# Seven products in place of eight for the first FFN's gate and up, with GpSimd making the weights' sums and upper parts

## The chip, the cores and the metric

One Trainium2 chip, the same program on all 8 cores. The metric is device microseconds of the slowest core, the median of several runs.

## The reference

One step of a one-layer streaming encoder. What matters here is its first sub-layer and that everything else follows it:

```python
def swiglu_ffn(x, g, w_gate, w_up, w_down):
    h = rmsnorm(x, g)
    return (jax.nn.silu(h @ w_gate) * (h @ w_up)) @ w_down

x = x + 0.5 * swiglu_ffn(x, lp['ffn1_norm'], lp['ffn1_w_gate'], lp['ffn1_w_up'], lp['ffn1_w_down'])
```

D_MODEL is 1024, D_FF 2816, all in fp32. Behind it come one projection with two mixers (band attention and a gated delta rule), cross attention, and a second FFN.

## The kernel before

Each core computes all T = 1040 tokens (1024 of the prompt and 16 sampled ones) of the first FFN and of the keys and values, as four blocks of BLK = 260 tokens, and after that only its own share. Activations lie as features on 128 partitions by tokens: `x1`, `xh`, `xl` have KD = 8 chunks of 128 features.

fp32 products are made of three passes of a faster type: a weight tile w is split in `w_hi` (rounded to fp32r) and `w_lo` = w - w_hi, an activation likewise, and `three_passes` (L289) sums hi*hi, hi*lo and lo*hi in PSUM. Each matmul loads a 128x128 tile of weights and streams 260 tokens.

`FirstFfn` (L428) has TURNS = 11 turns, each for two chunks of 128 hidden features. A turn has six units of weights (128x1024): gate 0, up 0, gate 1, up 1 and two of the down product. `product` computes one unit for one block: 8 chunks by 3 passes, 24 matmuls; 16 of them are 384 matmuls a turn. The down part has 4 blocks by 8 chunks, each 2 by 3 matmuls, 192 a turn. PSUM is a ring of 6 banks. Two banks serve the sums of the norms.

- SP (`weights_sync`, L303) loads units into RAW = 2 buffers `w_raw`; a buffer is free when its unit is split. Then come the `plain` weights of the later stages.
- GpSimd (`weights_split`, L323) makes `w_hi` (L334, an addition of zero) and `w_lo` (L337) of each unit in one of PART = 3 places, free when TensorE has done the unit before in it. It makes one product of two instructions for each unit and waits for TensorE in between.
- ScalarE makes `gate` = silu (L496), VectorE `hid` = up * gate (L505), the same rounded as `h_hi` (L506), and `h_lo` = hid - h_hi (L509). VectorE adds each down product to `x1` (L546).
- Ahead of the first turn, `FirstNorm` (L369) computes the norm: squares on ScalarE (L198), a sum over chunks on VectorE (L206), the sum over partitions on TensorE (L215), logarithm and exponential on ScalarE (L264, L267), scaling on VectorE (L274), and the split in `xh` (ScalarE, L281) and `xl` (VectorE, L287). The first turn runs three units block by block as the blocks come out of this. `norm2`, for the next stage, runs between the last down products.

`Projections` then makes keys and values with the same splitting of units, and its `gpsimd` (L700) issues the loads of `mem`, `mask` and `bias`, for which the attention waits. The order on each engine is the program's; nothing is planned at run time.

```python
for u in range(NSPLIT):
    s = u % PART
    pool.wait_ge(k.raw_landed[u % RAW], 16 * (u // RAW + 1))
    if u >= PART:
        pool.wait_ge(k.dense_done, unit_done(u - PART))
```

## Time and profile before

| what | us |
|---|---|
| runs (median; lowest, highest of 3) | 1584.54 (1584.12, 1765.25) |
| span of the profiled execution, slowest core (6) | 1583.2 |
| spans of the other cores | 1570.6 to 1580.3 |
| TensorE busy | 1492.8 |
| GpSimd busy, VectorE busy, ScalarE busy | 407.1, 634.1, 228.6 |

The span runs from the first to the last instruction of the slowest core; the run's own time lies 1.3 us above it by the median. PE is TensorE's matmuls, PEld its weight loads, DVE VectorE, ACT ScalarE, POOL GpSimd, SP the queue of the loads. L296 is the matmul line of `three_passes`.

### The profile page before, as it was taken

The numbers are of one execution on the slowest core, as the hardware profiler recorded it, in microseconds if no ns is written. First come the engines' busy times: TensorE is split into PE (matmuls) and PEld (weight loads), VectorE is DVE, ScalarE is ACT, GpSimd is POOL, SyncE is SP. The second block draws the span as 40 slices with busy tenths as digits, with TensorE's granted clock in tenths as the row PEclk, the third lists the DMA queues.
The fourth block names the chain that finished last, engine by engine and source line by source line (L and its number), as shares of the span: only waits on it lengthen the run. The fifth ranks groups of instructions, "written<-read, shape, count | busy, mean of one in ns | idle before, by whom it ended". The sixth has DMA issues, their size and how long they took to land.

```text
span 1583.2 us, 27064 instructions; the slowest of 8 cores (1570.6 to 1583.2 us)
## 1 busy us (share of the span) xinstructions
PE 1492.8 (94%) x11893; PEld 1442.1 (91%) x11893; DVE 634.1 (40%) x1248; ACT 228.6 (14%) x482; POOL 407.1 (26%) x215
## 2 busy tenths in 40 slices
PE   2899999999999999999989999799999998889997
PEld 2899999999999999999979997668899998879997
DVE  6762443424344342433495912732336442221001
ACT  2400000000000000000131211353212111121001
POOL 4143434253333425333333551300202000000000
PEclk9999999999999999999999999899999998899999
DMA  6011111111111111111101114924200003946783
GB/s 189 14 53 55 42 53 41 41 54 41 54 50 45 41 41 54 41 54 54 41 27 41 41 67 178 326 82 121 86 6 18 31 1 115 303 154 225 265 270 134
DMA packets 43140, 140.54 MB, mean 89 GB/s; under 512 B 4640, under 2 KB 11872, under 8 KB 41872
## 3 DMA queue, kind: packets, MB, share of 16 engines
q1 hardware_dynamic: 36848, 122.33, 23.7%
q0 software_dynamic: 2096, 11.39, 2.1%
q10 hardware_dynamic: 4080, 5.08, 0.9%
q8 instruction: 95, 1.56, 0.4%
q14 instruction: 21, 0.17, 0.0%
...
## 4 chain that ended last, share of the span: by engine, by line
PE 86%; DVE 7%; DMA 3%; ACT 1%; issue 1%; POOL 1%; DVEq 0%; ACTq 0%
PE psum L296 53%; PE psum L354 13%; PE psum L1416 3%; PE psum L1964 3%; PE psum L1428 2%; DVE tmp L274 2%; PE psum L684 2%; PE psum L582 2%; DVE partial L206 1%; DMA bias<-bias_in 1%; PE psum L1438 1%; DMA plain<-plain_units 1%; POOL bias L713 1%; DMA x<-xt 1%; PE psum L985 1%
## 5 line engine op out<-in xcount | busy, mean ns | idle before, releaser
L334 POOL TENSOR_TENSOR w_hi<-w_raw,zero 128x1024 fp32r<-128x1024 f32 x82 | 157.3, 1918 | 568.0 <-PE psum L296 555.4
L296 PE MATMUL psum<-xh,w_hi 128*128 128x260 f32 (+1 forms) x1728 | 247.9, 286 | 18.9 <-DVE xl L287 17.5
L296 PE MATMUL psum<-xl,w_hi 128*128 128x260 f32 (+1 forms) x1728 | 245.7, 285 | 0.0
L296 PEld LDWEIGHTS psum<-xh,w_hi 128*128 128x128 f32 x1728 | 226.2, 190 | 21.0 <-DVE xl L287 18.9
L296 PE MATMUL psum<-xh,w_lo 128*128 128x260 f32 (+1 forms) x1728 | 244.0, 283 | 0.0
L296 PEld LDWEIGHTS psum<-xl,w_hi 128*128 128x128 f32 x1728 | 225.4, 190 | 0.0
L296 PEld LDWEIGHTS psum<-xh,w_lo 128*128 128x128 f32 x1728 | 223.3, 188 | 0.0
L337 POOL TENSOR_TENSOR w_lo<-w_raw,w_hi 128x1024 fp32r<-128x1024 f32 x82 | 201.1, 2452 | 6.4
L546 DVE SCALAR_TENSOR_TENSOR x<-psum,x 128x260 f32<-128x260 f32 x352 | 145.8, 426 | 81.8 <-PE psum L296 81.8
L505 DVE TENSOR_TENSOR hid<-psum,gate 128x260 f32<-128x260 f32 x88 | 37.7, 429 | 350.7 <-PE psum L296 350.4
L296 PE MATMUL psum<-h_hi,w_hi 128*128 128x260 f32 x704 | 142.4, 284 | 0.6 <-DVE x L546 0.6
L296 PE MATMUL psum<-h_hi,w_lo 128*128 128x260 f32 x704 | 142.1, 283 | 0.0
L296 PE MATMUL psum<-h_lo,w_hi 128*128 128x260 f32 x704 | 141.6, 282 | 0.0
L496 ACT ACTIVATE gate<-psum 128x260 f32<-128x260 f32 x88 | 33.9, 387 | 669.2 <-PE psum L296 668.1
L296 PEld LDWEIGHTS psum<-h_hi,w_hi 128*128 128x128 f32 x704 | 108.9, 189 | 1.0 <-DVE x L546 0.9
L296 PEld LDWEIGHTS psum<-h_lo,w_hi 128*128 128x128 f32 x704 | 108.9, 189 | 0.0
L296 PEld LDWEIGHTS psum<-h_hi,w_lo 128*128 128x128 f32 x704 | 108.1, 188 | 0.0
L354 PE MATMUL psum<-h_f,plain 128*128 128x144 f32 x704 | 89.9, 286 | 1.3 <-DVE h_f L255 1.3
L354 PEld LDWEIGHTS psum<-h_f,plain 128*128 128x128 f32 x704 | 87.8, 190 | 1.5 <-issue 1.5
L509 DVE TENSOR_TENSOR h_lo<-hid,h_hi 128x260 fp32r<-128x260 f32 x88 | 73.0, 829 | 9.1
L354 PE MATMUL psum<-tmp,plain 128*128 128x144 f32 (+1 forms) x448 | 61.4, 297 | 2.8 <-DMA plain<-plain_units 2.7
L354 PEld LDWEIGHTS psum<-tmp,plain 128*128 128x128 f32 x448 | 59.5, 199 | 3.5 <-issue 3.2
(337 smaller groups left out, 1586.4 us busy)
## 6 DMA issues: line engine op xcount, KB each, us to landing
...
```

The lines of the kernel that those rows point to most:

```text
L274: m = dve.scalar_tensor_tensor(out=self.tmp[n % len(self.tmp)][:, c, 0:w], in0=self.x[:, c, self.at(n)], scalar=self.k.gains[:, g:g + 1], ...
L296: mm = pe.matmul(out, wl if part == 2 else wh, xl if part == 1 else xh, start=(part == 0 and i == 0), stop=(part == 2 and i == last))
L334: pool.tensor_tensor(k.w_hi[s][:, :], k.w_raw[u % RAW][:, :], k.zero[:, 0:1].to_broadcast([P, D]), ALU.add)\
L337: pool.tensor_tensor(k.w_lo[s][:, :], k.w_raw[u % RAW][:, :], k.w_hi[s][:, :].bitcast(F32), ALU.subtract)\
L354: mm = pe.matmul(out, k.plain[q % PLAIN][:, (place + c) * P:(place + c + 1) * P], xs(c), start=(c == 0), stop=(c == n - 1))
L496: act.activation(k.gate[:, blk(n)], k.ps[j % RING][:, 0:BLK], ACT.Silu).then_inc(k.gate_made, 1)
L505: dve.tensor_tensor(hid, up, g, ALU.mult).then_inc(k.hid_made, 1)
L509: dve.tensor_tensor(k.h_lo[:, c, blk(n)], hid, k.h_hi[:, c, blk(n)].bitcast(F32), ALU.subtract).then_inc(k.h_ready, 1)
L546: dve.scalar_tensor_tensor(out=x, in0=k.ps[j % RING][:, 0:BLK], scalar=0.5, in1=x, op0=ALU.mult, op1=ALU.add).then_inc(k.x_added, 1)
L582: mm = pe.matmul(bank[:, toks], k.mem[:, c, toks], k.plain[q % PLAIN][:, c * P:(c + 1) * P], start=(c == 0), stop=(c == KD - 1))
L1416: mm = pe.matmul(out, nt[:, j, :], self.halves(x[:, j * n:(j + 1) * n], l)[:, :, 0, :], start=True, stop=True)
L1964: mm = pe.matmul(tail_bank(k, d, 5), k.plain[q % PLAIN][:, d * P:(d + 1) * P], k.hid2[:, i % 2, :], start=(i == 0 and d % 3 == 0), stop=(i ...
```

## The change

Gate and up of one chunk of 128 hidden features, for two blocks of tokens, are read as a product of 2x2 blocks: rows gate and up, the inner dimension in two halves of 512, columns the two blocks of a side (SIDES = 2 sides, blocks 0, 1 and 2, 3). Instead of eight half products (128x512 by 512x260) it takes seven (Winograd's form) with sums of weights and of activations as operands. 22 pairs (p), two a turn, each have 7 products by 2 sides, 12 matmuls each: 168 matmuls for 192. The down product keeps its 192 matmuls a turn in another order.

- Weights come in halves of 128x512 (RAWS = 6 raw buffers, SLOTS = 5 places for hi and lo). In the first FFN half w lies in place w mod 5 and may be written when both sides have used half w - 5: the places of S2 and S1 of a turn's second pair come free with the products S3 and S4 of its first, those of a turn's first pair with the first and the second half of the down products before it. For each pair GpSimd makes four sums (`add_weights`) ahead of the third product's operand, then hi and lo of seven halves; for the down units hi and lo of four halves a turn.
- The activations' sums (T1 to T4) and their hi and lo parts are made once, before and during pair 0, by VectorE and ScalarE (7 kinds by 2 sides, 128x1040 each), and stay.
- The seven results are recombined: ScalarE copies the first (`copy_p1`), VectorE adds PSUM to it four times for each side (`u2`, `c22` twice, `c12`, `c21`), ScalarE makes silu of `c11` from PSUM and of `c12` in SBUF, VectorE multiplies (`hidden`), ScalarE rounds to `h_hi` (`upper`), VectorE subtracts (`lower`). The multiplication and the subtraction now each read two tiles of SBUF.
- TensorE's sum of squares in the first norm is made of 8 fp32 matmuls a block over the squares themselves, with no sum on VectorE. x is loaded in halves of chunks.
- The load of most of `masks` moves behind the dense stage, on GpSimd's queue in front of `mem`. Buffers are placed anew, some semaphores are shared.

```diff
-RAW, PART = 2, 3
...
+RAWS, SLOTS, LEAD = 6, 5, 4
+KINDS = 7
+K_A11, K_A12, K_S2, K_S1, K_S3, K_S4, K_A22 = range(KINDS)
...
+FIRST_ORDER = [(j, z) for z in range(SIDES) for j in range(5)] + [(j, z) for j in (5, 6) for z in range(SIDES)]
+ORDER = [(j, z) for j in range(KINDS) for z in range(SIDES)]
+READY = {1: 1, 3: 2, 0: 3, 2: 4}
+GATED_ORDER = [(s, z) for s in ("p1", "c11", "c12") for z in range(SIDES)] + [("hi", n) for n in READY]
+FIRST_GATED = [("p1", 0), ("c11", 0), ("p1", 1), ("c11", 1)] + GATED_ORDER[4:]
...
+def down_order(t):
+    if t == TURNS - 1:
+        return [(n, d) for n in range(NBLK) for d in range(KD)]
+    return [(n, KH * h + d) for h in range(2) for n in (1, 3, 0, 2) for d in range(KH)]
+def down_bank(t, i):
+    return (i + 4) % RING if t == TURNS - 1 else 2 + i % RING
...
+def half_done(w):
+    if w >= H_KV:
+        return unit_done(U_KV + (w - H_KV) // 2)
+    t, r = divmod(w, HALVES_TURN)
+    if r < 2 * KINDS:
+        return strassen_job(2 * t + r // KINDS, r % KINDS, 1) + 1
+    if t == TURNS - 1:
+        return PER_TURN * (t + 1)
+    return PER_TURN * t + GATED + DOWN // 2 * (1 + (r - 2 * KINDS) // 2)
...
+def raw_free(k, eng, r):
+    if r < R_KV and r % RAWS_TURN < 8:
+        p, m = 2 * (r // RAWS_TURN) + r % RAWS_TURN // 4, r % 4
+        if m == 0:
+            eng.wait_ge(k.w_added, 4 * p + 4)
+            return
+        eng.wait_ge(k.half_split, pair_half(p, (None, K_S4, K_S3, K_A22)[m]) + 1)
+        return
+    eng.wait_ge(k.half_split, (H_KV + r - R_KV if r >= R_KV else HALVES_TURN * (r // RAWS_TURN) + 2 * KINDS + r % RAWS_TURN - 8) + 1)
...
+def upper_half(k, pool, w):
+    t, r = divmod(w, HALVES_TURN)
+    half_free(k, pool, w)
+    if r >= 2 * KINDS:
+        raw_there(k, pool, half_raw(w))
+    else:
+        p, j = 2 * t + r // KINDS, r % KINDS
+        if j in (K_A11, K_A12, K_A22):
+            raw_there(k, pool, pair_raw(p, {K_A11: 0, K_A12: 1, K_A22: 3}[j]))
+        else:
+            pool.wait_ge(k.w_added, 4 * p + {K_S2: 2, K_S1: 2, K_S4: 3, K_S3: 4}[j])
+    pool.tensor_tensor(k.w_hi[PLACES[w]][:, :], half_fp32(k, w)[:, :], k.zero[:, 0:1].to_broadcast([P, HALF]), ALU.add).then_inc(k.half_hi, 1)
+def add_weights(k, pool, p):
+    w = pair_half(p, K_S2)
+    r11, r12, r21, r22 = (k.w_raw[pair_raw(p, m) % RAWS][:, :] for m in range(4))
+    s1, s2 = k.w_sum[PLACES[w + 1]][:, :], k.w_sum[PLACES[w]][:, :]
+    for m in range(4):
+        raw_there(k, pool, pair_raw(p, m))
+    for v in (w, w + 1):
+        half_free(k, pool, v)
+    pool.tensor_tensor(s1, r21, r22, ALU.add).then_inc(k.w_added, 1)
+    pool.wait_ge(k.w_added, 4 * p + 1)
+    pool.tensor_tensor(s2, s1, r11, ALU.subtract).then_inc(k.w_added, 1)
+    pool.wait_ge(k.w_added, 4 * p + 2)
+    pool.wait_ge(k.half_split, w)
+    pool.tensor_tensor(r12, r12, s2, ALU.subtract).then_inc(k.w_added, 1)
+    pool.tensor_tensor(r21, r11, r21, ALU.subtract).then_inc(k.w_added, 1)
+    pool.wait_ge(k.w_added, 4 * p + 4)
+def lower_half(k, pool, w):
+    pool.wait_ge(k.half_hi, w + 1)
+    pool.tensor_tensor(k.w_lo[PLACES[w]][:, :], half_fp32(k, w)[:, :], k.w_hi[PLACES[w]][:, :].bitcast(F32), ALU.subtract)\
+        .then_inc(k.half_split, 1)
...
-    for u in range(NSPLIT):
-        s = u % PART
-        pool.wait_ge(k.raw_landed[u % RAW], 16 * (u // RAW + 1))
-        if u >= PART:
-            pool.wait_ge(k.dense_done, unit_done(u - PART))
-        pool.tensor_tensor(k.w_hi[s][:, :], k.w_raw[u % RAW][:, :], k.zero[:, 0:1].to_broadcast([P, D]), ALU.add)\
-            .then_inc(k.unit_hi, 1)
-        pool.wait_ge(k.unit_hi, u + 1)
-        pool.tensor_tensor(k.w_lo[s][:, :], k.w_raw[u % RAW][:, :], k.w_hi[s][:, :].bitcast(F32), ALU.subtract)\
-            .then_inc(k.unit_split, 1)
-        if u == U_KV:
+    for w in range(H_KV):
+        t, r = divmod(w, HALVES_TURN)
+        if r < 2 * KINDS and r % KINDS == K_S2:
+            add_weights(k, pool, 2 * t + r // KINDS)
+        upper_half(k, pool, w)
+        lower_half(k, pool, w)
+    for w in range(H_KV, H_ALL):
+        half_free(k, pool, w)
+        raw_there(k, pool, half_raw(w))
+        pool.tensor_tensor(k.w_hi[PLACES[w]][:, :], k.w_raw[half_raw(w) % RAWS][:, :], k.zero[:, 0:1].to_broadcast([P, HALF]), ALU.add)\
+            .then_inc(k.half_hi, 1)
+        lower_half(k, pool, w)
+        if w == H_KV + 1:
             k.norm2.lower(pool, 0)
...
+    def terms(self, dve, z):
+        k = self.k
+        t1, t2, t4 = (k.x_sum[z][t][:] for t in (T1, T2, T4))
+        dve.wait_ge(k.chunks_scaled, KD * (2 * z + 2))
+        dve.tensor_tensor(t1, k.b12[z][:], k.left[:, 0:KH, :], ALU.subtract).then_inc(k.t_added, 1)
+        dve.wait_ge(k.t_added, 4 * z + 1)
+        dve.tensor_tensor(t2, k.x_sum[z][B22][:], t1, ALU.subtract).then_inc(k.t_added, 1)
+        dve.wait_ge(k.t_added, 4 * z + 2)
+        dve.tensor_tensor(t4, k.left[:, KH:KD, :], t2, ALU.subtract).then_inc(k.t_added, 1)
+    def term3(self, dve, z):
+        k = self.k
+        dve.tensor_tensor(k.x_sum[z][T3][:], k.x_sum[z][B22][:], k.b12[z][:], ALU.subtract).then_inc(k.t_added, 1)
...
+            w = pair_half(p, j)
+            pe.wait_ge(k.half_split, w + 1)
+            if p == 0:
+                pe.wait_ge(k.x_split, SPLIT_ORDER.index((z, j)) + 1)
+            if j == K_A11:
+                if p and p % 2 == 0:
+                    pe.wait_ge(k.x_added, DOWN * (p // 2 - 1) + DOWN)
+                elif p:
+                    pe.wait_ge(k.gated, gated_no(p - 1, "c11", z))
+            elif j == K_A12:
+                pe.wait_ge(k.gated, gated_no(p, "p1", z))
+            elif j == K_S2 and p:
+                pe.wait_ge(k.combined, combined_no(p - 1, "u2", z))
+            elif j == K_S1 and p:
+                pe.wait_ge(k.combined, combined_no(p - 1, "c12", z))
+            elif j == K_S3 and p:
+                pe.wait_ge(k.combined, combined_no(p - 1, "c21", z))
+            elif j == K_S4:
+                pe.wait_ge(k.combined, combined_no(p, "c22_half", z))
+            elif j == K_A22:
+                pe.wait_ge(k.combined, combined_no(p, "c22", z))
+            s, out = PLACES[w], k.ps[2 * (0, 0, 1, 2, 3, 2, 3)[j] + z][:, 0:BLK]
+            first, last = j not in (K_A12, K_S4, K_A22), KH - 1
+            for part in range(3):
+                for c in range(KH):
+                    cols = slice(c * P, c * P + P)
+                    mm = pe.matmul(out, (k.w_lo if part == 2 else k.w_hi)[s][:, cols],
+                                   (k.bl if part == 1 else k.bh)[z][j][:, c, :],
+                                   start=(first and part == 0 and c == 0), stop=(part == 2 and c == last),
+                                   skip_group_check=True)
+            mm.then_inc(k.dense_done, 1)
...
+    def copy_p1(self, act, p, z):
+        k = self.k
+        act.wait_ge(k.dense_done, strassen_job(p, K_A11, z) + 1)
+        if p:
+            act.wait_ge(k.hid_made, NBLK * (p - 1) + READY[2 * z])
+        act.activation(k.u2[z][:, :], k.ps[z][:, 0:BLK], ACT.Copy).then_inc(k.gated, 1)
+    def gate11(self, act, p, z):
+        k = self.k
+        act.wait_ge(k.dense_done, strassen_job(p, K_A12, z) + 1)
+        if p:
+            act.wait_ge(k.h_ready, NBLK * (p - 1) + READY[2 * z])
+        act.activation(k.g11[z][:, :], k.ps[z][:, 0:BLK], ACT.Silu).then_inc(k.gated, 1)
...
+    def upper(self, act, p, n):
+        k = self.k
+        act.wait_ge(k.hid_made, NBLK * p + READY[n])
+        act.activation(k.h_hi[:, p % 2, blk(n)], (k.c22 if n % 2 else k.g11)[n // 2][:, :], ACT.Copy).then_inc(k.gated, 1)
...
+    def add_u2(self, dve, p, z):
+        k = self.k
+        dve.wait_ge(k.dense_done, strassen_job(p, K_S2, z) + 1)
+        dve.wait_ge(k.gated, gated_no(p, "p1", z))
+        dve.tensor_tensor(k.u2[z][:, :], k.ps[2 + z][:, 0:BLK], k.u2[z][:, :], ALU.add).then_inc(k.combined, 1)
...
+    def hidden(self, dve, p, n):
+        k, z = self.k, n // 2
+        if n % 2:
+            dve.wait_ge(k.gated, gated_no(p, "c12", z))
+            dve.wait_ge(k.combined, combined_no(p, "c22", z))
+            out, other = k.c22[z][:, :], k.c12[z][:, :]
+        else:
+            dve.wait_ge(k.gated, gated_no(p, "c11", z))
+            dve.wait_ge(k.combined, combined_no(p, "c21", z))
+            out, other = k.g11[z][:, :], k.u2[z][:, :]
+        dve.tensor_tensor(out, out, other, ALU.mult).then_inc(k.hid_made, 1)
...
+            for p in (2 * t, 2 * t + 1):
+                if p:
+                    for step in (self.add_u2, self.start_c22, self.add_c22):
+                        for z in range(SIDES):
+                            step(dve, p, z)
+                for z in range(SIDES):
+                    self.add_c12(dve, p, z)
+                for z in range(SIDES):
+                    self.hidden(dve, p, 2 * z + 1)
+                self.add_c21(dve, p, 0)
+                self.hidden(dve, p, 0)
+                self.lower(dve, p, 1)
+                self.lower(dve, p, 3)
+                self.add_c21(dve, p, 1)
+                self.hidden(dve, p, 2)
+                self.lower(dve, p, 0)
+                self.lower(dve, p, 2)
...
+        pool.dma_start(k.masks[:, :], k.masks_in[:, P:]).then_inc(k.masks_loaded, 16)
         pool.dma_start(k.mem[:], k.memt).then_inc(k.mem_loaded, 16)
```

VectorE's list ahead of the first turn is, in order: scale block 0 (8 instructions), lower B11, B21, scale block 1, T1, T2, T4, lower T2, T1, T3 and its lower, scale block 2, lower B11, B21 of side 1, one `u2`, scale block 3, T1, T2, T4, lower T2, T1, T3 and its lower, then the recombinations of pair 0 with lower B22 and T4 of both sides among them.

## Rows read from the trace of the kernel before

**Rows 1.** The page, busy time of each engine.

```profile
PE 1492.8 (94%) x11893; PEld 1442.1 (91%) x11893; DVE 634.1 (40%) x1248; ACT 228.6 (14%) x482; POOL 407.1 (26%) x215
```

**Rows 2.** The chain that ended last in order of time: start, us, what.

```profile
65.36 721.89 PE psum L296 x6024
...
983.25 21.27 DMA bias<-bias_in
```

**Rows 3.** Windows, one turn: us, busy (count) of PE, PEld, DVE, ACT, POOL, clock.

```profile
387.81:456.80 68.99, 68.99 (x578) 68.99 (x578) 26.00 (x57) 3.10 (x8) 25.83 (x12) 1.00 0.14 47
```

**Rows 4.** Groups of GpSimd's instructions by form: busy us, mean ns.

```profile
L713 POOL TENSOR_TENSOR bias<-bias,mask 128x640 f32<-128x640 f32 x8 | 12.0, 1532 | 0.0
...
L1492 POOL TENSOR_TENSOR mt<-nt,masks 128x512 f32<-128x512 f32 x8 | 10.1, 1268 | 120.3 <-DVE nt L1610 120.3
```

**Rows 5.** Timeline of GpSimd at the head of a turn.

```profile
318.82 1.89 POOL L334 TENSOR_TENSOR w_hi<-w_raw,zero 128x1024 fp32r<-128x1024 f32 x1 [18.64 <-PE psum L296]
320.79 2.39 POOL L337 TENSOR_TENSOR w_lo<-w_raw,w_hi 128x1024 fp32r<-128x1024 f32 x1
323.13 1.89 POOL L334 TENSOR_TENSOR w_hi<-w_raw,zero 128x1024 fp32r<-128x1024 f32 x1
```

**Rows 6.** One line's instructions (L546, L509): duration ns min/median/max.

```profile
L546 DVE SCALAR_TENSOR_TENSOR x<-psum,x x352: 408/428/431, 90.8 to 806.4; 128x260 f32<-128x260 f32 x176
...
L509 DVE TENSOR_TENSOR h_lo<-hid,h_hi x88: 429/717/1589, 57.8 to 779.5; 128x260 fp32r<-128x260 f32 x88
```

**Rows 7.** Timeline, 341.7 to 344 us, VectorE beside GpSimd.

```profile
341.77 1.89 POOL L334 TENSOR_TENSOR w_hi<-w_raw,zero 128x1024 fp32r<-128x1024 f32 x1 [7.11 <-PE psum L296]
...
342.53 1.42 DVE L509 TENSOR_TENSOR h_lo<-hid,h_hi 128x260 fp32r<-128x260 f32 x1
...
343.75 2.47 POOL L337 TENSOR_TENSOR w_lo<-w_raw,w_hi 128x1024 fp32r<-128x1024 f32 x1
```

**Rows 8.** Timeline in the first norm, GpSimd and VectorE.

```profile
15.43 2.35 POOL L337 TENSOR_TENSOR w_lo<-w_raw,w_hi 128x1024 fp32r<-128x1024 f32 x1
16.00 1.93 DVE L274 SCALAR_TENSOR_TENSOR tmp<-x,gains,rinv 128x130 f32<-128x130 f32 x1
17.73 1.94 POOL L334 TENSOR_TENSOR w_hi<-w_raw,zero 128x1024 fp32r<-128x1024 f32 x1
17.85 1.98 DVE L274 SCALAR_TENSOR_TENSOR tmp<-x,gains,rinv 128x130 f32<-128x130 f32 x1
```

**Rows 9.** Timeline, the first norm and the end of turn 0.

```profile
11.00 1.07 ACT L198 ACTIVATE squares<-x 128x1040 f32<-128x1040 f32 x1 [8.96 <-DMA x<-xt]
29.40 2.46 DVE L287 TENSOR_TENSOR xl<-tmp,xh 128x1040 fp32r<-128x1040 f32 x2
45.35 1.23 PE L215 MATMUL psum<-partial,ones 128*128 128x260 f32 x2 [2.40 <-DVE partial L206]
58.24 3.29 DVE L274 SCALAR_TENSOR_TENSOR tmp<-x,gains,rinv 128x260 f32<-128x260 f32 x8
111.82 1.89 POOL L334 TENSOR_TENSOR w_hi<-w_raw,zero 128x1024 fp32r<-128x1024 f32 x1 [18.64 <-PE psum L296]
```

**Rows 10.** Timeline, the last down products and the next stage's first ones.

```profile
806.13 1.11 PE L296 MATMUL psum<-xh,w_hi 128*128 128x260 f32 x8
```

**Rows 11.** Windows with a pause of TensorE and behind one; PEclk is the third last column.

```profile
43.05:45.30 2.25, 0.00 (x0) 0.00 (x0) 2.25 (x2) 2.23 (x2) 0.00 (x0) 0.97 0.00 0
45.30:52.00 6.70, 5.66 (x22) 4.92 (x23) 6.64 (x10) 3.66 (x5) 0.00 (x0) 0.50 0.01 2
803.40:804.80 1.40, 0.00 (x0) 0.00 (x0) 1.40 (x2) 0.00 (x0) 1.40 (x1) 1.00 0.00 0
804.90:808.30 3.40, 3.40 (x27) 3.34 (x28) 2.52 (x7) 2.71 (x3) 2.65 (x2) 1.00 0.02 5
1002.20:1004.80 2.60, 0.00 (x0) 0.01 (x1) 2.60 (x9) 0.21 (x1) 0.00 (x0) 0.91 0.95 318
1004.80:1007.70 2.90, 2.88 (x12) 2.90 (x13) 2.87 (x5) 0.00 (x0) 2.88 (x4) 0.50 0.99 329
```

More of the change, by code:

```diff
@@ L186, in wait @@
     def wait(self, eng, signal, n):
-        eng.wait_ge(signal, self.before + n)
+        first = NBLK if any(signal is s for s in self.k.first_too) else 0
+        eng.wait_ge(signal, first + self.before + n)
     def at(self, n):
@@ L380, in scalar @@
         act.preload_act_table_set("natural_log_exp_and_others")
+        norm = self.norm
         act.wait_ge(k.loaded, 1)
[L383 to L394 removed]
@@ new lines, in scalar @@
+        norm.square(act, 0)
+        norm.root(act, 0)
+        norm.square(act, 1)
+        norm.upper(act, 0, B11)
+        norm.upper(act, 0, B21)
+        norm.root(act, 1)
+        norm.square(act, 2)
+        norm.upper(act, 0, T2)
+        norm.upper(act, 0, T1)
+        self.copy_p1(act, 0, 0)
+        norm.root(act, 2)
+        norm.square(act, 3)
+        norm.upper(act, 0, T3)
+        norm.root(act, 3)
+        norm.upper(act, 1, B11)
+        norm.upper(act, 1, B21)
+        self.gate11(act, 0, 0)
```

595 lines of the change are left out of this document (378 added, 217 removed).

## The prediction

> **What bounds the kernel now.** I read the page first: TensorE is busy 94% of the span, every other engine under half of it [rows 1]. The chain of waits says where: one piece of 6024 matmuls of L296 in 721.89 us without a break, the first FFN [rows 2], so a matmul of 260 columns costs 0.1198 us there. The window of one turn agrees: 68.99 us, TensorE busy through all of it at full clock, VectorE 26.0, GpSimd 25.8, ScalarE 3.1 us [rows 3]; 576 x 0.1198 is 69.0. A turn is worth what its matmuls are, and the question for the change is whether it stays so.
>
> **What goes.** 22 pairs lose 24 of 192 matmuls each: 528 x 0.1198 = 63.3 us, 5.75 a turn, which would leave turns of 63.3 us (528 matmuls). A product (12 matmuls) is 1.44 us, a pair 20.1, a down product 0.72.
>
> **What GpSimd gets.** Two-input instructions take 1.27 us for 512 columns and 1.53 for 640 [rows 4], 2.39 for 1024 [rows 5]: 2.1 to 2.2 ns a column and 0.2 at the start. The upper part takes 1.89 for 1024 [rows 5]; for 512, which no row shows, between half of it (0.95) and 1.27, and I take 1.03 (1.69/2 plus the 0.2). From start to start, hi to lo is 0.08 longer than hi alone, and lo to the next hi 0.05 shorter than lo (1.97 and 2.34 in [rows 5]). So a half costs 1.11 + 1.22 = 2.33 us, four sums 5.3 (two or three wait for the one before), a pair 7 x 2.33 + 5.3 = 21.6 against TensorE's 20.1, and a turn 43.2 + 4 x 2.33 = 52.5 of 63.3 us (before: 25.8). GpSimd doesn't bound a turn, but it does bound the pairs, and it never rests during them.
>
> **What that does to VectorE.** An instruction of VectorE with PSUM among its inputs takes 0.43 us whatever GpSimd does (408 to 431 ns in 352 cases, [rows 6]). The subtraction with two SBUF inputs takes 0.43 alone, but up to 1.59 [rows 6]. [Rows 7] show why: the one at 342.53 ends at 343.95, 0.29 behind GpSimd's `w_hi` (end 343.66), and GpSimd's next one takes 2.47 where it takes 2.39 undisturbed. In [rows 8] GpSimd runs without a pause: the scale at 16.00 ends at 17.93, behind `w_lo` (17.78), the next at 19.83, behind `w_hi` (19.67). So VectorE gets one such instruction for each of GpSimd's, between two of them. Before, 8 such instructions stand in a turn and GpSimd is mostly idle. After, there are 16 (a multiplication and a subtraction for each of 4 blocks, twice), and GpSimd is at work where they stand: each costs about 1.35 us (1.03 or 1.27 of GpSimd's, 0.05 to 0.15 of its start, my mean over sums and halves) in place of 0.43.
>
> The Trainium skill ("SBUF — State Buffer", section "SBUF: two separate sides") says that the two engines' shared port pair is held for a whole instruction and the other engine fully blocks. The trace agrees for VectorE. By that rule GpSimd would also lose VectorE's whole 0.43 us for each, where [rows 7] show 0.08; that is the third rival.
>
> **Walk through a steady turn** (0.06 us for a semaphore, 0.31 from a product's last issue to its reader, 0.39 and 0.42 for ScalarE's copies and silus).
> - Head: A11 waits for the last `x_added`, 0.31 + 0.43 + 0.06 = **0.8**. A11 and A12 cover 5.75 us. GpSimd's sums wait for the last down product too (S1's place), then 5.2 + 2.4 for hi and lo of S2: ready at 7.7, wanted at 6.3, **1.4**.
> - Between the pairs: count from the start of product A22, side 0. TensorE has four products (5.75 us) before A12 wants the banks that `copy_p1` has read. VectorE: `c12` of side 1 at 0.3 to 0.7, the first `hidden` slips through by 1.3, `hidden` 3 at 2.7, `c21` 3.1, `hidden` 0 at 4.1, two `lower` at 5.6 and 7.0, `c21` 7.4, `hidden` 2 at 8.5. Then ScalarE, in its order, `upper` 2 and the copy: 9.4. Pause of TensorE **3.65**. Without the waits for GpSimd the same list ends at about 4 us, and nothing stands still. The second pair's S2 is late then only by what is hidden behind this pause.
> - Before the down products: two products (2.9 us) cover the list to the first `lower`: `c12` 0.7, `hidden` 1.4 and 2.6, `c21` 2.9, `hidden` 4.0, `lower` 5.3. **2.4**.
> - The seventh down product waits for the first `x_added`, behind one `hidden` and two `lower`: **0.5**.
> Sum 8.75 against 5.75 saved: a turn of 72.0 us, 3.0 longer than before. Ten turns: +30.
>
> **The clock.** Pauses of such length have shown a price: after 2.25 us without a matmul the granted clock is 0.50 for 6.7 us, after 2.6 us again 0.50, while the pause of 1.4 us at 803.4 leaves it at 1.00 [rows 11]. A stretch of 3.4 us at 1.2 GHz in place of 2.4 costs 1.7 us. Per turn two pauses are over 2.3 us. Bounds: none (0) and two of 6.8 us (6.8 a turn). I take one of 3.4 us, 1.7 a turn, as the gaps are filled between: **+19**.
>
> **The start.** Before, turn 0 ends at 111.8 [rows 9]. After: squares at 11 us as before, 8 fp32 matmuls of 0.45 to 0.9 us (two records in 1.23, cold, [rows 9]) in place of the 3.9 us sum, scaling from about 17 us. VectorE's list up to the last term's lower part of side 1 is 32 scales of 0.41 (3.29 for 8), 18 instructions of 128x1040 at 1.23 [rows 9], one addition: 35.7 us, so 52.5 if nothing blocked. GpSimd is busy with the first seven halves and four sums meanwhile (and waits for TensorE in between); I add 12 (bounds 0 and 20, ten to fifteen boundaries of about 1 us): 64 to 65. TensorE then has six more products with waits on `c22` and T4, pair 0 ends at 79.5, with 168 of 528 matmuls done; 360 more are 43.1, with the 6.5 of pauses 129. **+17**.
>
> **The end of it.** The last down product ended at 806.1 [rows 10], 4.3 behind the 11th turn's grid for the sums of the second norm; that stays, and the last turn's other order of banks adds **2**. Keys and values take halves: 4.66 us for 11.5 of matmuls, hidden. The load of `masks` (0.33 MB) now stands in front of `mem`, `mask` and `bias` on GpSimd's queue, and the chain waits for `bias` (21.27 us, [rows 2]): 0.55 to issue and 1.5 to move, **+2**. The last stages don't change; RAWS loads of 256 KB have over 6 us each.
>
> **Sum.** 17 + 30 + 2 + 19 + 2 = +70 on the span of 1583.2, 1653; the runs' median lies 1.3 above the span: **1655 us**. About 2% (1553 to 1616) is what a measurement can tell from no change.
>
> **The rivals.**
> 1. *Cover holds (the other side).* If GpSimd is idle at the joints, or its short instructions let VectorE in more often than once each, the chains end in time. Then a turn is 63.3 + 0.8 + 1.4 + 1.3 for S2 of the second pair = 66.9, the start -2, the sum -2 - 21 + 2 + 2 and 0 for the clock: **1565**. It decides where a joint's list takes under 5.75 us, that is under 0.85 us for each instruction with two SBUF inputs. If GpSimd also has the sums early, turns are 64.1 and the time is **1538**, faster by over 2%. For it: GpSimd has 10.8 us of slack a turn. Against: that slack lies in the down products, where places are full, not in the pairs (21.6 against 20.1).
> 2. *The clock falls at both pauses* for 6.8 us each, as at 45.3: 5.1 a turn more, **1711**. For it, the rows; against, the busy stretches on both sides, as the 6.8 us followed two pauses close together.
> 3. *GpSimd loses 0.43 us for each of VectorE's*: 16 a turn make 6.9 in place of 1.3. Part is hidden in the down products, some 1.7 reach TensorE: +19, **1673**. That the rows show 0.08 speaks against it.
>
> **Numbers.** Forecast 0.52, rival 1 0.27 (0.08 of it the faster form), rival 2 0.10, rival 3 0.11. Range 1590 to 1705: it leaves out rival 2 and most of rival 1, while the forecast's own bounds (clock 0 to two falls, start 0 to 20, GpSimd's upper part 0.95 to 1.27 us, which moves a turn by -0.4 to +1.9) lie inside. Faster 0.08, same 0.20 (rival 1 and a thin tail of the forecast), slower 0.72.
>
> **What would show it.** Turns of 72 to 75 us in the windows, TensorE idle some 9 us in each. `hidden` and `lower` with means over 1 us, the recombining additions at 0.43. GpSimd near 53 to 56 us a turn. Two pauses a turn, before A12 of the second pair (released by `copy_p1`) and before the first down product (by `h_lo`), the granted clock below 1 behind some. Wrong: turns under 69 us; means of `hidden` under 0.8; pauses released by `w_lo` of GpSimd alone, which would make GpSimd the bound by itself.

## The result, and the profile after

The changed kernel takes 1684.89 us (median of 4 runs, 1674.64 to 1812.79) against 1584.33 us before: a ratio of 1.058, 95% interval 1.056 to 1.060. The ratio leaves out the runs in which cores of one die show a lower clock than the others and the time is longer (1692.97 and 1812.79 us, before 1765.25). The forecast was 1655 us, in a range of 1590 to 1705, with slower at 0.72. The profiled execution took 1674.64 us, with a span of 1672.7 on core 6 (the other cores 1659.5 to 1671.9), against 1583.2 before. So the forecast's sum of +70 on the span has to be held against +89.5.

The page of the changed kernel, busy time of each engine, the granted clock in 40 slices, and the shares of the chain that ended last by engine and by line:

```profile
PE 1488.4 (89%) x11419; PEld 1427.6 (85%) x11419; DVE 771.8 (46%) x1384; ACT 284.9 (17%) x622; POOL 722.5 (43%) x600
...
PEclk8789999999999999999989999989999998999999
...
PE 55%; POOL 29%; DVE 7%; DMA 3%; issue 3%; ACT 1%; POOLq 0%; SPq 0%; DVEq 0%; ACTq 0%
PE psum L404 22%; PE psum L564 12%; POOL w_lo L515 12%; POOL w_hi L490 10%; PE psum L1814 3%; PE psum L2364 3%; PE psum L1826 2%; PE psum L1081 2%; PE psum L980 2%; POOL w_sum L502 2%; POOL w_raw L508 2%; POOL w_sum L504 2%; PE psum L709 2%; POOL w_raw L507 2%; DMA bias<-bias_in 1%
```

TensorE has fewer matmuls in a longer span, 89% busy for 94%, and the first FFN's one unbroken piece of matmuls [rows 2] is gone. The page gives GpSimd 29% of the chain; a part of that rests on a wait that it names wrongly, as shown below. The windows of the changed kernel say where the time is: the stretch to the end of turn 0, one steady turn, two short stretches in it behind TensorE's long pauses, and the last turn (us, busy and count of PE, PEld, DVE, ACT, POOL, then the granted clock, DMA share and GB/s):

```profile
0.00:140.00 140.00, 94.69 (x592) 89.02 (x592) 90.95 (x126) 35.53 (x52) 66.26 (x61) 0.83 0.24 67
...
440.30:515.40 75.10, 67.30 (x528) 66.56 (x528) 38.38 (x68) 7.93 (x20) 52.85 (x45) 0.95 0.15 43
468.80:472.90 4.10, 4.09 (x22) 4.10 (x23) 1.75 (x2) 0.53 (x2) 3.94 (x5) 0.61 0.16 58
490.00:493.30 3.30, 3.23 (x15) 3.26 (x16) 3.05 (x5) 0.42 (x1) 2.21 (x2) 0.53 0.27 79
...
815.60:898.60 83.00, 69.76 (x538) 68.51 (x539) 47.85 (x79) 17.72 (x28) 57.58 (x46) 0.94 0.16 45
```

A turn is 75.1 us where it was 68.99 [rows 3]. VectorE went from 26.0 us in 57 instructions to 38.4 in 68, GpSimd from 25.8 to 52.9. Turn 0 ends at 140.0 (before 112.1), the last turn takes 83.0 (before 73.7), and the last down product's sum ends at 898.6 (before 806.8). That places the difference: start +27.9, nine turns +54.6, last turn +9.3, everything behind it -2.3; together +89.5.

Which waits make up TensorE's idle time in the steady turn (the view of waits, 440.3 to 515.4: us in total, times, longest):

```profile
PE psum L709 <- ACT u L752: 3.6, 1, 3.6
PE psum L404 <- POOL w_lo L515: 2.3, 1, 2.3
PE psum L709 <- POOL w_lo L515: 1.4, 1, 1.4
PE psum L709 <- DVE x L944: 0.6, 1, 0.6
```

These are four of the five places of the prediction's walk through a turn. The pause of 3.6 is the one between the pairs, released by `copy_p1` on ScalarE, which stands behind VectorE's list. The one of 2.3 is ahead of the down products, and there the view names the wrong engine. It puts the wait down to the `w_lo` that ended at 489.7 us, the last of the turn's four down halves, but the first down product needs only the first two, made by 484.7. What came last was VectorE's first `h_lo`:

```profile
488.49 2.67 DVE L875 TENSOR_TENSOR h_lo<-c,h_hi 128x260 fp32r<-128x260 f32 x2
...
490.07 0.66 PE L404 MATMUL psum<-h_hi,w_hi 128*128 128x260 f32 x2 [2.27 <-POOL w_lo L515]
```

The run with filled pauses, below, names `h_lo` there, and with one-input instructions the pause is gone while GpSimd works on as before. The ones of 1.4 (for S2) and 0.6 (for the last `x_added`) are at the turn's head, its first products. Instructions in the same turn, by group (busy us, mean ns):

```profile
L515 POOL TENSOR_TENSOR w_lo<-w_raw,w_hi 128x512 fp32r<-128x512 f32 x14 | 18.3, 1308 | 1.1
...
L490 POOL TENSOR_TENSOR w_hi<-w_raw,zero 128x512 fp32r<-128x512 f32 x14 | 14.9, 1067 | 11.2 <-PE psum L404 11.2
...
L875 DVE TENSOR_TENSOR h_lo<-c,h_hi 128x260 fp32r<-128x260 f32 x4 | 5.6, 1434 | 0.0
...
L870 DVE TENSOR_TENSOR c<-c,c 128x260 f32<-128x260 f32 x4 | 4.4, 1129 | 0.0
...
L870 DVE TENSOR_TENSOR g<-g,u 128x260 f32<-128x260 f32 x4 | 3.7, 919 | 0.4
L875 DVE TENSOR_TENSOR h_lo<-g,h_hi 128x260 fp32r<-128x260 f32 x4 | 3.5, 905 | 0.1
...
L829 DVE TENSOR_TENSOR u<-psum,u 128x260 f32<-128x260 f32 x4 | 1.7, 429 | 15.6 <-PE psum L709 15.6
```

All are tiles of 260 columns on VectorE. With PSUM among the inputs one takes 429 ns as before [rows 6]; with two inputs in SBUF 905 to 1434. Why, the timeline between the pairs shows. VectorE (start, us, what):

```profile
466.97 0.97 DVE L870 TENSOR_TENSOR g<-g,u 128x260 f32<-128x260 f32 x1
467.86 2.69 DVE L875 TENSOR_TENSOR h_lo<-g,h_hi 128x260 fp32r<-128x260 f32 x2
```

and GpSimd in the same stretch:

```profile
466.20 1.44 POOL L508 TENSOR_TENSOR w_raw<-w_raw,w_raw 128x512 f32<-128x512 f32 x1
467.72 1.11 POOL L490 TENSOR_TENSOR w_hi<-w_sum,zero 128x512 fp32r<-128x512 f32 x1
468.91 1.36 POOL L515 TENSOR_TENSOR w_lo<-w_sum,w_hi 128x512 fp32r<-128x512 f32 x1
```

GpSimd's three end at 467.64, 468.83 and 470.27; VectorE's end at 467.94 and (the second of the two) 470.55, each 0.3 us behind one of them. VectorE gets one such instruction for each of GpSimd's, as in [rows 7, 8]. These rows show the pattern; the one-input run shows that it is the cause.

### The profile page after: what moved, and what is told of

The parts are those of the page before. It is cut to its first block, busy times and chain, and to the rows that moved or that the text cites. A ratio compares the mean times of both kernels' runs of the same rounds, so it can differ in the third digit from the quotient of the medians.

```text
span 1672.7 us, 27703 instructions; the slowest of 8 cores (1659.5 to 1672.7 us)
## 1 busy us (share of the span) xinstructions
PE 1488.4 (89%) x11419; PEld 1427.6 (85%) x11419; DVE 771.8 (46%) x1384; ACT 284.9 (17%) x622; POOL 722.5 (43%) x600
## 4 chain that ended last, share of the span: by engine, by line
PE 55%; POOL 29%; DVE 7%; DMA 3%; issue 3%; ACT 1%; POOLq 0%; SPq 0%; DVEq 0%; ACTq 0%
PE psum L404 22%; PE psum L564 12%; POOL w_lo L515 12%; POOL w_hi L490 10%; PE psum L1814 3%; PE psum L2364 3%; PE psum L1826 2%; PE psum L1081 2%; PE psum L980 2%; POOL w_sum L502 2%; POOL w_raw L508 2%; POOL w_sum L504 2%; PE psum L709 2%; POOL w_raw L507 2%; DMA bias<-bias_in 1%
## 5 line engine op out<-in xcount | busy, mean ns | idle before, releaser
L709 PE MATMUL psum<-bh,w_hi 128*128 128x260 f32 x1232 | 209.2, 293 | 83.5 <-ACT u L752 39.0
L515 POOL TENSOR_TENSOR w_lo<-w_raw,w_hi 128x512 fp32r<-128x512 f32 x186 | 251.1, 1350 | 14.6
L709 PEld LDWEIGHTS psum<-bh,w_hi 128*128 128x128 f32 x1232 | 176.4, 197 | 90.7 <-issue 75.2
L490 POOL TENSOR_TENSOR w_hi<-w_raw,zero 128x512 fp32r<-128x512 f32 x154 | 165.6, 1075 | 153.4 <-PE psum L404 114.1
L709 PE MATMUL psum<-bh,w_lo 128*128 128x260 f32 x1232 | 206.9, 292 | 0.0
L709 PE MATMUL psum<-bl,w_hi 128*128 128x260 f32 x1232 | 205.7, 290 | 0.0
L709 PEld LDWEIGHTS psum<-bh,w_lo 128*128 128x128 f32 x1232 | 178.2, 199 | 0.0
L709 PEld LDWEIGHTS psum<-bl,w_hi 128*128 128x128 f32 x1232 | 176.4, 197 | 0.0
L829 DVE TENSOR_TENSOR u<-psum,u 128x260 f32<-128x260 f32 x44 | 18.9, 429 | 160.2 <-PE psum L709 160.2
L502 POOL TENSOR_TENSOR w_sum<-w_raw,w_raw 128x512 f32<-128x512 f32 x22 | 30.1, 1368 | 100.3 <-PE psum L404 92.0
L534 POOL TENSOR_TENSOR w_hi<-w_raw,zero 128x512 fp32r<-128x512 f32 x32 | 40.0, 1250 | 71.0 <-PE psum L404 65.4
## 6 DMA issues: line engine op xcount, KB each, us to landing
bias<-bias_in POOLq DMA_DIRECT2D x2, 1280.0 KB, 22.1
```

The costliest lines, as they stand in the source:

```text
L490: pool.tensor_tensor(k.w_hi[PLACES[w]][:, :], half_fp32(k, w)[:, :], k.zero[:, 0:1].to_broadcast([P, HALF]), ALU.add).then_inc(k.half_hi, 1)
L502: pool.tensor_tensor(s1, r21, r22, ALU.add).then_inc(k.w_added, 1)
L515: pool.tensor_tensor(k.w_lo[PLACES[w]][:, :], half_fp32(k, w)[:, :], k.w_hi[PLACES[w]][:, :].bitcast(F32), ALU.subtract)\
L534: pool.tensor_tensor(k.w_hi[PLACES[w]][:, :], k.w_raw[half_raw(w) % RAWS][:, :], k.zero[:, 0:1].to_broadcast([P, HALF]), ALU.add)\
L709: mm = pe.matmul(out, (k.w_lo if part == 2 else k.w_hi)[s][:, cols], (k.bl if part == 1 else k.bh)[z][j][:, c, :], start=(first and part = ...
```

## The experiments

**One input in place of two.** Sixteen multiplications and subtractions a turn become a VectorE instruction of the same size with one input; so the product of gate and up and the lower parts of the hidden values are left out.

```diff
-        dve.tensor_tensor(out, out, other, ALU.mult).then_inc(k.hid_made, 1)
+        dve.tensor_reduce(out, other.rearrange("p (n o) -> p n o", o=1), AX_X, ALU.add).then_inc(k.hid_made, 1)
...
-        dve.tensor_tensor(k.h_lo[:, p % 2, blk(n)], (k.c22 if n % 2 else k.g11)[n // 2][:, :],
-                          k.h_hi[:, p % 2, blk(n)].bitcast(F32), ALU.subtract).then_inc(k.h_ready, 1)
+        dve.tensor_reduce(k.h_lo[:, p % 2, blk(n)], (k.c22 if n % 2 else k.g11)[n // 2][:, :].rearrange("p (n o) -> p n o", o=1),
+                          AX_X, ALU.add).then_inc(k.h_ready, 1)
```

> VectorE's `hidden` and `lower` of the first FFN are replaced by a one-input instruction of the same 260 columns (a sum over one element), so the multiplication and the subtraction are left out; count, order and waits stay. Theory (VectorE's two-input instructions wait for GpSimd's): each takes about 0.4 us, both long pauses of a turn (3.55 and 2.27 us) go, the granted clock stays 1.00 through the turns, and a turn falls from 75.1 to 66 to 68 us, with 0.6 and 1.35 at its head left and 1 to 2 us of waiting for `w_lo` in the second pair; about 1600 us in all. Rival A (the recombination's list through VectorE and ScalarE is too long by itself): the pauses shrink by less than half, a turn over 71. Rival B (GpSimd can't supply the pairs): the pauses stay, released by `w_lo` of GpSimd, a turn over 73.

1592.85 us, beside 1585.5 for the kernel before on that chip. Its groups in a steady turn, and the window of that turn:

```profile
L875 DVE TENSOR_REDUCE h_lo<-g 128x260 fp32r<-128x260 f32 x4 | 1.7, 420 | 0.3 <-ACT h_hi L769 0.3
L870 DVE TENSOR_REDUCE c<-c 128x260 f32<-128x260 f32 x4 | 1.7, 419 | 0.3 <-ACT c L764 0.3
```

```profile
400.20:467.90 67.70, 64.27 (x528) 63.50 (x528) 27.85 (x69) 7.93 (x20) 51.42 (x45) 1.00 0.15 48
```

GpSimd works as much as before (51.4 us), and yet these instructions take 0.42 us. The pause of 3.55 between the pairs and the one ahead of the down products are gone, and the clock stays at 1.00: 7.4 us of a turn hang on the second SBUF input. What is left over 63.3 (528 matmuls) is the head (0.61 and 1.35) and a wait of 1.50 for S2 of the second pair, which GpSimd makes late and which the pause of 3.55 had hidden.

**GpSimd without its sums.** Each sum on one column; S1 and S2 use a raw half, so the sums of the weights are left out.

```diff
-    pool.tensor_tensor(s1, r21, r22, ALU.add).then_inc(k.w_added, 1)
+    pool.tensor_tensor(s1[:, 0:1], r21[:, 0:1], r22[:, 0:1], ALU.add).then_inc(k.w_added, 1)
```

> GpSimd's four sums of weights for each pair are made on 1 column instead of 512, and the upper and lower parts of S1 and S2 are taken from a raw half: the sums are left out, 5.3 us of GpSimd's 21.6 for a pair become under 1. Theory: the head's wait for S2 (1.35 us) goes; the two long pauses stay within 0.7 us of 3.55 and 2.27, as GpSimd's upper and lower parts still stand beside VectorE's list; a turn 73 to 74.5 us. Rival B (supply): all waits of the pairs shrink with GpSimd's load, a turn under 70.

1637.35 us, and turns between 69.5 and 73.8: mostly less than expected, and more than a bound by GpSimd alone would leave. The head's 1.35 is gone and the middle pause fell to 2.0 (the sums are among the instructions that VectorE waited behind), the one ahead of the down products rose to 2.9. Two neighbouring turns, windows:

```profile
350.30:419.80 69.50, 63.94 (x528) 63.41 (x528) 35.92 (x68) 7.86 (x20) 44.24 (x45) 1.00 0.16 46
419.80:492.00 72.20, 66.72 (x528) 66.18 (x528) 36.07 (x68) 7.85 (x20) 44.23 (x44) 0.95 0.16 45
```

In both, TensorE has the same pauses, 0.6, 2.0 and 2.9. One ran at full clock throughout, the other had two stretches of 3.4 us at half clock, and is 2.7 us longer: a fall of the clock costs 1.35 us here.

**VectorE's list in the order that TensorE wants it.** First in the even pairs alone (`c21` of side 1 moved ahead of all `lower`), then in odd pairs too, where `lower` follows each `hidden` and the first residual sums stand between.

```diff
+                 if p % 2 == 0:
+                    for step, m in ((self.hidden, 1), (self.hidden, 3), (self.add_c21, 0), (self.hidden, 0), (self.add_c21, 1),
+                                    (self.hidden, 2), (self.lower, 1), (self.lower, 3), (self.lower, 0), (self.lower, 2)):
+                        step(dve, p, m)
+                    continue
```

> Only VectorE's order behind the first pair of each turn changes: c21 of side 1 and `hidden` 2 stand ahead of the four `lower`. Theory: `copy_p1` of the next pair is released two two-input instructions (2.7 us) sooner, the pause of 3.55 us falls to about 0.8 and the clock's fall behind it goes, while S2 of the second pair is now late by about 1.4; the pause before the down products stays. A turn of 72 us for 75.1, about 1650 us. Rival B (supply): the time comes back in full as a wait for `w_lo`, a turn over 74.

1649.46 us, ratio 1.041 (1.036 to 1.045), turns of 72.5 to 73.9. The 3.55 became 0.74 and 1.23, the second of them a wait for S2 that the longer pause had hidden, as the prediction's walk says. Two neighbouring turns, windows:

```profile
353.70:426.20 72.50, 65.77 (x528) 64.82 (x528) 40.32 (x69) 7.93 (x20) 53.12 (x45) 0.98 0.14 45
426.20:498.70 72.50, 64.73 (x528) 63.61 (x528) 40.32 (x69) 7.93 (x20) 53.12 (x45) 1.00 0.14 45
```

The first has a stretch of 3.4 us at half clock behind the pause ahead of the down products, the second has none, and both take 72.5 us: where the clock stayed up, TensorE reached its seventh down product sooner and waited 1.05 us there for the first `x_added`. So a fall costs nothing where a wait for another engine stands behind it.

```diff
+                if p < 2 * TURNS - 1:
+                    order = "h1 h3 c0 h0 c1 h2 l1 l3 l0 l2" if p % 2 == 0 else "h1 l1 h3 c0 l3 c1 x h0 x l0 x x h2 x x l2"
```

> VectorE's order behind both pairs of a turn is changed: behind the first as in the run before, behind the second each block's `lower` follows its `hidden` at once, `c21` comes before `hidden` 0, and the first additions of down products stand between them. Theory: no list at a joint is longer than what TensorE has to do meanwhile; both long pauses and the clock's falls go, left are 0.6 and 1.35 us at the head, 0.7 at the copy and 1.3 for S2 of the second pair. A turn of 68 us for 75.1, about 1605 us. Rival B (supply): the pauses come back as waits for `w_lo`, a turn over 71.

1627.79 us, ratio 1.027 (1.025 to 1.029), with the turns as expected: 68.6 us, pauses of 0.61, 1.34, 0.79 and 1.23, no fall of the clock. The rest was not. In this profile the cores 0 and 1 stand at a low clock for 129 us of a late stage where the others don't. Windows of cores 0 and 2:

```profile
1061.00:1190.00 129.00, 125.33 (x729) 104.78 (x728) 33.07 (x80) 38.68 (x88) 10.35 (x8) 0.81 0.29 83
...
1061.00:1190.00 129.00, 122.73 (x881) 105.77 (x881) 40.55 (x99) 42.53 (x96) 10.36 (x8) 1.00 0.29 85
```

The same kernel was run again:

> The kernel of e5_order_both once more, with more runs: there its turns took 68.6 us as forecast, but the two slowest cores had the clock at 0.81 through 1061 to 1190 us, behind the first FFN, where another core had 1.00. If that was this profile's and these two runs' alone, the time is 1603 to 1612 us (1627.8 less the 18 to 25 us by which cores 2 to 7 were shorter); if it belongs to the kernel, 1625 to 1630 again.

1612.15 us, ratio 1.018 (1.005 to 1.030), turns of 68.7. Three of its four runs take 1610 to 1613 us; in the fourth (1634.06) cores 0, 1, 6 and 7 have mean clocks of 0.954 to 0.958, the other four 0.973 to 0.979. The kernel before has the same in one of its runs on that chip (1609.48 us, cores 0 and 1 at 0.968 and 0.966). So the low clock does not come from the order. The order is worth 6.4 us a turn: 75.1 to 68.7.

**The pauses filled.** Matmuls into columns of PSUM that nothing reads, 28 ahead of the second pair's A12 and 17 ahead of the down products, so that TensorE waits as long but is at work.

```diff
+                if p % 2 and z == 0:
+                    fill(28, w, k.bh[0][K_A12], 2)
...
+                if i == 0:
+                    fill(17, down_half(t, 0, 0), k.bh[0][K_A12], 2)
```

> 28 matmuls into unused columns of PSUM stand before TensorE's wait of 3.55 us and 17 before that of 2.27 us in every turn; nothing else changes. Theory (each pause costs a stretch of 3.4 us at half clock behind it): the granted clock stays 1.00, the stretch behind is twice as fast, a turn falls by 2 x 1.7 to 71.7 us, about 1650 us. Rival C (the clock's fall costs nothing, as TensorE waits for GpSimd behind it anyway): a turn stays within 0.5 us of 75.1.

1662.3 us (1650.79 and 1673.82), ratio 1.049 (1.018 to 1.080). Turns of 72.90, the clock at 1.00 in all of them. The fillers end before what TensorE waits for: 0.31 us of the first pause is left and 0.67 of the second, which the view now puts down to `h_lo`; A12 of the second pair begins 28.4 us behind the turn's head as in the change. A turn is 2.2 us shorter than in the change although fillers (5.4 us) and what is left of the two pauses are 0.6 longer than the pauses were: 2.8 us for two falls, beside 2.7 by the two turns without sums.

**The upper parts on ScalarE.** From half 7 on ScalarE makes them, with VectorE's order as in the change.

```diff
+    if w >= 7:
+        pool.activation(k.w_hi[PLACES[w]][:, :], half_fp32(k, w)[:, :], ACT.Copy).then_inc(k.act_hi, 1)
+        return
```

> ScalarE makes the upper parts of the first FFN's weights (from the eighth half on; copies of 128x512 of about 0.63 us) instead of GpSimd, as it does for the activations; VectorE's order is the change's own. Theory: GpSimd has 26 instructions a turn for 44, a third of the occasions on which a two-input instruction of VectorE waits goes, and it is idle between pairs; the pause before the down products goes, the one at the copy falls to about 2.6 (ScalarE's list is longer), S2 at the head waits 1 us. A turn of 69.5 us, about 1617 us. Rival A (the recombination's own list): both pauses stay above 2 us, a turn over 73. Rival D (ScalarE becomes late, with 18 copies more a turn): pauses released by ScalarE grow, a turn over 75.

1596.8 us, ratio 1.008 (1.005 to 1.010): better than expected, with turns of 67.5 and 69.0 us alternating. Windows of one of each:

```profile
334.00:403.10 69.10, 65.67 (x528) 64.93 (x528) 31.50 (x68) 17.82 (x38) 33.52 (x27) 0.98 0.15 47
403.10:470.60 67.50, 64.22 (x528) 63.48 (x528) 31.51 (x69) 17.92 (x38) 33.32 (x27) 1.00 0.16 48
```

One fall of the clock is most of the difference again. GpSimd is down to 33.5 us, and the subtractions into `h_lo` to 426 and 720 ns.

**Both.** Upper parts on ScalarE, VectorE's list in TensorE's order, and the wait for the residual sums moved from A11 to S2, behind two products that don't need it.

```diff
-                if p and p % 2 == 0:
-                    pe.wait_ge(k.x_added, DOWN * (p // 2 - 1) + DOWN)
...
+                if p % 2 == 0:
+                    pe.wait_ge(k.x_added, DOWN * (p // 2 - 1) + DOWN)
```

> Both changes of the two runs before, and TensorE waits for the last added down product at S2 of the next turn instead of at A11. Theory: the gains add up but for what both remove: 1 us at the head (S2's sums come after the down products), 0.8 to 1.4 at the copy in the second pair, no fall of the clock; a turn of 65.5 to 66.5 us against 69.0 of the kernel before the change, while the start stays 15 to 20 us behind it and the last turn 3 to 8: about 1578 us, within 2% of the kernel before. If GpSimd's supply were the bound, a turn would stay over 69 and the time over 1600.

1575.46 us, ratio 0.994 (0.992 to 0.996): 6% below the change and 0.6% below the kernel before, which is within the 2% that count as the same. One turn, window and groups:

```profile
456.70:522.70 66.00, 63.69 (x530) 63.31 (x530) 30.75 (x68) 17.89 (x38) 33.50 (x27) 1.00 0.18 49
```

```profile
L492 ACT ACTIVATE w_hi<-w_sum 128x512 fp32r<-128x512 f32 x4 | 2.5, 626 | 0.0
L777 ACT ACTIVATE h_hi<-c 128x260 fp32r<-128x260 f32 x4 | 1.7, 422 | 2.7 <-DVE c L887 2.7
...
L892 DVE TENSOR_TENSOR h_lo<-c,h_hi 128x260 fp32r<-128x260 f32 x4 | 1.6, 422 | 0.6 <-ACT h_hi L777 0.5
```

ScalarE takes 0.63 us for what costs GpSimd 1.07, and VectorE's subtractions are at 0.42; its multiplications, beside a GpSimd that makes the sums, still take 0.93 and 0.71. The turn is 3.0 us shorter than before, the 5.75 of matmuls less 2.8 for its two pauses (1.10 and 1.19, and some 0.2 each at their ends). But turn 0 ends at 127.5 (before 112.1), which takes back 15.4 of the 27.4 that nine turns bring.

**The start alone.** The first norm's scaling, the activations' sums and their lower parts as one-input instructions; so the gain and the factor of the norm, those sums and the lower parts are left out.

```diff
-            dve.scalar_tensor_tensor(out=self.place(n, c), in0=k.x1[:, c, blk(n)], scalar=k.gains[:, c:c + 1],
-                                     in1=k.rinv1[n % 2][:, :], op0=ALU.mult, op1=ALU.mult).then_inc(k.chunks_scaled, 1)
+            dve.tensor_reduce(self.place(n, c), k.x1[:, c, blk(n)].rearrange("p (n o) -> p n o", o=1), AX_X, ALU.add)\
+                .then_inc(k.chunks_scaled, 1)
```

> In the first norm VectorE's scaling, the sums T1 to T4 and the lower parts of the activations are replaced by one-input instructions of the same shapes (their arithmetic is left out); the turns are the change's. Turn 0 ended at 140.0 us where the kernel before had 112.1. Theory: some 12 us of the 28 are waits for GpSimd and a part of the rest the clock's falls behind the pauses that these make: the end of turn 0 comes to 120 to 128 us, about 1670 us in all. Rival E (the list is simply longer, and the clock falls because TensorE has little to do): turn 0 still ends after 134 us.

1670.23 us (1661.83 in the profiled execution and 1678.62). Turn 0 ends at 122.2 in place of 140.0, the other turns are 75.1 as in the change. TensorE's waits up to the end of turn 0 in the changed kernel:

```profile
PE psum L709 <- DVE bl L666: 20.4, 3, 11.6
PE psum L583 <- ACT sq L594: 13.5, 3, 6.6
```

and in this one:

```profile
PE psum L583 <- ACT sq L594: 11.5, 3, 8.2
PE psum L709 <- DVE bl L666: 7.4, 2, 4.4
```

18 of the start's 28 us are VectorE's waits for GpSimd and what follows from them. Nearly all of it is TensorE's idle time, 45.3 us in the changed kernel to the end of turn 0 and 29.0 here; it is busy 94.7 and 93.2 us.

**GpSimd's lower parts in two.** Each of 256 columns, twice as many, so that a running instruction ends sooner.

```diff
+    for cols in (slice(0, HALF // 2), slice(HALF // 2, HALF)):
+        part = pool.tensor_tensor(k.w_lo[PLACES[w]][:, cols], half_fp32(k, w)[:, cols],
+                                  k.w_hi[PLACES[w]][:, cols].bitcast(F32), ALU.subtract)
```

> GpSimd makes each lower part of the weights in two instructions of 256 columns instead of one of 512 (0.73 us each by the lines of the kernel before, in place of 1.27); all else is the change's. Theory (VectorE's two-input instruction waits for the end of GpSimd's running one, whichever its length): the same busy share of GpSimd but shorter instructions; `h_lo` and `hid` of VectorE fall from means of about 1.17 and 1.02 to about 0.95 and 0.85, the pauses of 3.55 and 2.27 us shrink by 0.7 to 1.5 each, while GpSimd's load grows by 0.2 to 0.25 us for each half, 5 a turn, and S2 comes later by about 0.3 at the head and by more in the second pair: a turn of 73 to 75. Rival F (the two engines share the port and slow each other in proportion): the means stay within 5% and the turn is over 76.

1635.7 us, turns of 71.2: less than the 73 to 75 expected, and far from the over 76 of an engine that pays for the extra starts. Groups in a steady turn:

```profile
L516 POOL TENSOR_TENSOR w_lo<-w_raw,w_hi 128x256 fp32r<-128x256 f32 x28 | 20.9, 766 | 1.1
...
L877 DVE TENSOR_TENSOR h_lo<-g,h_hi 128x260 fp32r<-128x260 f32 x4 | 5.1, 1305 | 0.0
L877 DVE TENSOR_TENSOR h_lo<-c,h_hi 128x260 fp32r<-128x260 f32 x4 | 4.5, 1170 | 0.0
L872 DVE TENSOR_TENSOR c<-c,c 128x260 f32<-128x260 f32 x4 | 3.6, 925 | 0.0
L872 DVE TENSOR_TENSOR g<-g,u 128x260 f32<-128x260 f32 x4 | 2.3, 577 | 0.4
```

GpSimd's lower parts cost 1.53 us for two where one was 1.31, and still VectorE's sixteen are shorter together: 15.9 us by their means where they were 17.5. TensorE's two long pauses are 1.95 and 1.19 us. Three of the four groups shrink, but `h_lo<-g` grew from 905 to 1305 ns. The sum fits a wait to the end of whatever runs; the single groups did not come out as expected, and how much they gain by place was not taken apart. Here too turns with and without a stretch of 3.4 us at half clock take 71.2 us each: in those without it TensorE waits 1.28 us for S2 of the second pair, in those with it the slower matmuls cover that wait.

## Why the prediction was right, and where it was not

The forecast was slower at 1655 us, with TensorE waiting for VectorE's list behind GpSimd, and this is what happened. Its number is 20 us short of the two runs that the ratio uses (1674.64 and 1676.81): three terms were too small and one too large.

**What bounds it, and the matmuls that go.** Right. A turn has 528 matmuls; with full cover it would be 63.3, and the 66.0 of the best version is that and its pauses.

**GpSimd.** Right: 52.5 us a turn forecast, 52.9 measured; the upper part for 512 columns, which no row of before had, 1.03 against 1.07.

**VectorE's cost of two inputs.** The mechanism is shown by the one-input run, and the halved instructions fit it in the sum. The size of 1.35 us each was too high as a mean (0.9 to 1.4), since the last ones behind the second pair find GpSimd waiting. The walk itself did not use it: its six two-input instructions between the pairs have 7.0 us together, and they took 7.2 (2.34 for two, 0.99, 2.92 for two, 0.97).

**The walk.** The profile counts as busy up to 0.27 us at the ends of a pause (the last matmul's record runs 0.16 us past the point at which the next could start, and the first four take 0.07 to 0.11 longer). With 0.27 each, TensorE's four pauses are 0.88, 1.62, 3.82 and 2.54 against 0.8, 1.4, 3.65 and 2.4. The 0.5 at the seventh down product did not come. The walk put two slow `lower` ahead of the first addition; they took 0.99 us together, with GpSimd at rest, and the addition ended at 493.8, 3.8 us behind the first down product, where six products take 4.3 even at full clock. That the sum comes so close, 8.86 against 8.75, is in part luck: four terms 0.1 to 0.2 short each, one of 0.5 too many. That the second pair's S2 is late behind the long pause showed as soon as that pause was gone (1.2 to 1.5 us).

**The clock: mis-sized.** The step took one stretch of 3.4 us a turn, 1.7. The clock fell at both pauses in every one of the nine turns, 3.4 us each; by the two turns of the run without sums each costs 1.35 and not 1.7, together 2.7. Pauses, falls and matmuls give 63.3 + 8.9 + 2.7 = 74.9 of 75.1. Over nine turns the term is 9 us short.

**The start: mis-sized.** +17 and 1.7 for the clock against +27.9, 9 us short. The unblocked estimate (12 less, turn 0 ending at 117) was 5 below the 122.2 of the one-input start, and the blocking was 18 in place of 12. Of the 18, 16 are idle time of TensorE. Without the blocking the start is still 10 us behind the kernel before. TensorE is idle 6 us less there, but busy 93.2 us for 592 matmuls where it was 77.5 for 591. Two things stand in that: the 64 fp32 matmuls of the squares are busy some 20 us where the norm's ten took 4.1 (the step used them only for the start of the first scaling), and the granted clock to the end of turn 0 is 0.89, and 0.83 in the changed kernel, where it was 0.97 (the step left this out). How much each of the two is worth was not separated.

**The last turn: the step took the wrong order.** +2 was set for its order of banks; its pause ahead of the down products was walked like the others'. But `down_order` begins with block 0 there, whose `READY` is 3: it needs the third `lower`, not the first. VectorE and TensorE in the changed kernel's last turn:

```profile
866.92 0.96 DVE L870 TENSOR_TENSOR g<-g,u 128x260 f32<-128x260 f32 x1
867.81 0.99 DVE L875 TENSOR_TENSOR h_lo<-g,h_hi 128x260 fp32r<-128x260 f32 x2
...
868.32 0.77 PE L404 MATMUL psum<-h_hi,w_hi 128*128 128x260 f32 x2 [5.20 <-POOL w_lo L515]
```

The third `lower` is the first of the pair at 867.81, and TensorE starts at 868.32 after 5.2 us, 2.9 more than elsewhere, with a stretch of 6.8 us at half clock in place of 3.4. Of that stretch 2.7 us lie in the pause and 4.1 behind it, so it costs only some 0.3 more than one of 3.4 (an estimate, 1.35 x 4.1 / 3.4). A steady turn of 75.07, these 2.9 and 0.3, and the 4.7 us by which the last turn of the kernel before was longer than its others make 83.0, the time measured. The forecast of the turn is 80.4; 1.4 of the 2.6 are the clock and the walk as in the other turns, 1.2 the order, 3.2 in place of 2. The reading rests on the code and these rows; the last turn's order was not tried alone. In the one-input run a pause of 1.5 us is left there and none in the other turns, as that order would have it.

**The end.** +2 for `bias` and the last stages: they came out 2.3 shorter. `bias` did land later (22.1 us by the page, after `masks` and `mem`), but the span does not show it.

**The sum.** Short by 9 at the start, by 12 in nine turns (75.07 for 73.7, 9 of it the clock) and by 3 in the last; over by 4 at the end: 20, and the span misses 19.5. The end's error is luck that hid a part of the others.

**The rivals.** The first (cover holds) is out: the instructions took 0.9 to 1.4 us, over its 0.85, and both lists overran TensorE's cover. The one-input run shows what it would have been worth: a turn of 67.7 where it said 66.9. The second had the falls at both pauses right and their length wrong, 3.4 for 6.8. Of the third, GpSimd's 45 instructions take 52.85 us beside sixteen of VectorE's two-input ones and 51.42 beside one-input ones: 0.09 us for each, not 0.43.

The Trainium skill ("SBUF — State Buffer", section "SBUF: two separate sides") has each of the two engines fully blocked while the other holds the shared ports. For VectorE the rows agree, 0.3 us behind GpSimd's end. For GpSimd the measurement differs, 0.09 where a whole instruction would be 0.43. By the same section ScalarE never waits for these ports: its 164 upper parts of weights beside both engines, in the run with both edits, take 614 to 638 ns, which agrees.
